# Latent scores of two heads at once in 64- and 32-row parts, and another order in the last projection tile

### What does this kernel compute?

```python
q_nope = _rms_norm(q[..., :MLA_NOPE_DIM], mla_q_nope_norm_g[l])          # 4 heads x 64
q_rope = _rotate(_rms_norm(q[..., MLA_NOPE_DIM:], mla_q_rope_norm_g[l]), ...)  # 4 heads x 32
k_nope = _rms_norm(kv[..., :MLA_NOPE_DIM], mla_k_nope_norm_g[l])         # 4 heads x 64
k_rope = _rotate(_rms_norm(kr, mla_k_rope_norm_g[l]), cos[None], sin[None])   # one, 32
sc = (jnp.einsum('bqhd,bkhd->bhqk', qn, k_nope, preferred_element_type=jnp.float32)
      + jnp.einsum('bqhr,bkr->bhqk', qr, k_rope, preferred_element_type=jnp.float32)) * scale
p = jax.nn.softmax(sc, axis=-1)
return jnp.einsum('bhqk,bkhe->bqhe', p.astype(v.dtype), v)
```

### What was edited?

The latent keys and queries are stored in another layout: the 64-wide parts of two heads lie above each other in 128 partitions, and the 32-wide rotary part is stored four times, at partitions 0, 32, 64 and 96 (queries: twice for each head). The scores of two latent heads are made in one go, in step 2 (maps 8 and 9) and in step 4 (maps 10 and 11), by four products of 64 rows and four of 32 rows; VectorE and ScalarE still take one map in each of the steps 2 to 5. In the last projection tile `up_kv` comes ahead of the keys' chunk, and `turn_mla` in the middle of the values' chunk. The gains of the latent queries and keys come by two more small loads.

```diff
         kT = L.take(DH, SEQ)
-        kmT = L.take(MH, SEQ)
+        knT = L.take(MH // 2, SEQ)
+        krT = L.take(SEQ)
+        L.at += SEQ
         V = L.take(NT, DH * DV)
         VM = L.take(NT, MH * MV)
...
-        qc, kc = L.take(MH, MQ), L.take(MH, MQ)
+        qc, kc = L.take(MH * P), L.take(3 * P)
         latT = L.take(3, P)
-        rt, rt2 = L.take(MH, ROPE), L.take(MH, ROPE)
+        rt, rt2 = (flat(qreg, 7 * SEQ + i * MH * ROPE, (MH, ROPE)) for i in range(2))
         qout = L.take(2 * HALF)
         wuq, wukv = L.take(2, MH * MQ), L.take(MH * P)
...
+        qcn, kcn = (a[:, 0:MH * NOPE].rearrange("p (h d) -> p h d", h=MH) for a in (qc, kc))
+        qcr = qc[:, MH * NOPE:MH * P].rearrange("p (h a r) -> p h a r", h=MH, a=2)
+        kcr = kc[:, MH * NOPE:3 * P].rearrange("p (g r) -> p g r", g=4)
...
+        def load_small(sp, layer):
+            sp.dma_start(cur[:, :], small[layer]).then_inc(s.cur_loaded, 16)
+            with nc.allow_non_contiguous_dma(reason="two columns of 64 gains"):
+                for h in range(2):
+                    sp.dma_start(gqk[h * NOPE:(h + 1) * NOPE, :],
+                                 small[layer, 0:NOPE, C_MQG:C_MKG + 1]).then_inc(s.cur_loaded, 16)
...
-            def project(c, odd):
+            def project(c, odd, rows=range(KD)):
                 c0, w = CHUNKS[c]
-                pe.wait_ge(s.proj_kept, kept.next())
-                for k in range(KD):
+                if rows[0] == 0:
+                    pe.wait_ge(s.proj_kept, kept.next())
+                for k in rows:
                     t = pe.matmul(PS[:, c * HALF:c * HALF + w], hT1[odd][:, k, :], win[:, k, c0:c0 + w],
                                   start=(k == 0), stop=(k == KD - 1))
-                t.then_inc(s.proj_full, 1)
+                if rows[-1] == KD - 1:
+                    t.then_inc(s.proj_full, 1)
...
-                for c, bank, full, src in ((ta, PA, s.ta_full, qc), (tb, PB, s.tb_full, kc)):
+                for c, bank, full, src, parts in ((ta, PA, s.ta_full, qc, 4), (tb, PB, s.tb_full, kc, 3)):
                     pe.wait_ge(c.sem, c.next())
-                    for h in range(MH):
-                        t = pe.transpose(bank[0:MQ, h * P:(h + 1) * P], src[:, h, :], ident)
+                    for j in range(parts):
+                        t = pe.transpose(bank[:, j * P:(j + 1) * P], src[:, j * P:(j + 1) * P], ident)
                     t.then_inc(full, 1)
...
-                    project(1, odd)
-                    up_kv()
-                    if not last:
+                    if last:
+                        up_kv()
+                        project(1, odd)
+                        project(2, odd, range(KD // 2))
+                        turn_mla()
+                        project(2, odd, range(KD // 2, KD))
+                    else:
+                        project(1, odd)
+                        up_kv()
                         turn_x()
-                    project(2, odd)
-                    turn_mla()
+                        project(2, odd)
+                        turn_mla()
...
-                        if u < DH:
-                            r = slice(64 * (m % 2), 64 * (m % 2) + 64)
-                            t = pe.matmul(S[m % 2][:, ks], q[r, u * P:(u + 1) * P], kT[r, u, ks],
-                                          start=True, stop=True)
-                        else:
-                            t = pe.matmul(S[m % 2][:, ks], q[0:MQ, u * P:(u + 1) * P], kmT[0:MQ, u - DH, ks],
-                                          start=True, stop=True)
+                        r = slice(64 * (m % 2), 64 * (m % 2) + 64)
+                        t = pe.matmul(S[m % 2][:, ks], q[r, u * P:(u + 1) * P], kT[r, u, ks],
+                                      start=True, stop=True)
...
+            def scores_mla(q, pair):
+
+                free_scores(2 * pair + 9, expd.k, biased.k)
+                at = HALF + pair * P
+                for half in range(2):
+                    ks = slice(half * HALF, (half + 1) * HALF)
+                    for h in range(2):
+                        r = slice(NOPE * h, NOPE * h + NOPE)
+                        pe.matmul(S[h][:, ks], q[r, at:at + P], knT[r, pair, ks], start=True, stop=False)
+                at += 2 * P
+                for h in range(2):
+                    for half in range(2):
+                        ks = slice(half * HALF, (half + 1) * HALF)
+                        r = slice((2 * h + half) * ROPE, (2 * h + half + 1) * ROPE)
+                        t = pe.matmul(S[h][:, ks], q[r, at:at + P], krT[r, ks], start=False, stop=True,
+                                      tile_position=((2 * h + half) * ROPE, 0))
                     t.then_inc(s.scores_ready, 1)
...
-                        if u <= 5:
+                        if u < 2:
                             scores(q, u + 2)
+                        if u in (2, 4):
+                            scores_mla(q, u // 2 - 1)
...
-                scaled(qout[0:MQ, HALF:2 * HALF], PA[0:MQ, :], der[0:MQ, MQS:MQS + 1]).then_inc(s.ta_free, 1)
+                scaled(qout[:, HALF:HALF + 2 * P], PA[:, 0:2 * P], der[:, MQS:MQS + 1])
+                scaled(qout[:, HALF + 2 * P:2 * HALF], PA[:, 2 * P:4 * P], MQ ** -0.5).then_inc(s.ta_free, 1)
...
-                    keep_projected(i, ORDER[1:4])
-                    if not last:
+                    if last:
+                        keep_projected(i, ORDER[1:3])
+                        roots(12)
+                        keep_projected(i, ORDER[3:4])
+                        keep_mla(i - 1)
+                        roots(NSTAT)
+                        keep_projected(i, ORDER[4:])
+                    else:
+                        keep_projected(i, ORDER[1:4])
                         keep_x(1 - odd)
-                    roots(12)
-                    keep_projected(i, ORDER[4:])
-                    keep_mla(i - 1)
-                    roots(NSTAT)
...
-                dve.tensor_tensor(kc[:, :, NOPE:MQ], over(rt[:, 0, :], MH), over(rt2[:, 0, :], MH),
+                dve.tensor_tensor(kcr, over(rt[:, 0, :], MH), over(rt2[:, 0, :], MH),
                                   ALU.add).then_inc(s.pj_normed, 1)
...
-                do(dve.tensor_tensor(qc[:, :, 0:NOPE], q[:, :, 0:NOPE], bc(st[:, 2, 0:4], NOPE), ALU.mult))
-                do(dve.tensor_tensor(kc[:, :, 0:NOPE], k[:, :, 0:NOPE], bc(st[:, 2, 8:12], NOPE), ALU.mult))
+                do(dve.tensor_tensor(qcn, q[:, :, 0:NOPE], bc(st[:, 2, 0:4], NOPE), ALU.mult))
+                do(dve.tensor_tensor(kcn, k[:, :, 0:NOPE], bc(st[:, 2, 8:12], NOPE), ALU.mult))
...
-                dve.tensor_tensor(qc[:, :, NOPE:MQ], rt[:, :, :], rt2[:, :, :], ALU.add).then_inc(s.mla_normed, 1)
+                dve.tensor_tensor(qcr, *(a.unsqueeze(2).broadcast_to([P, MH, 2, ROPE]) for a in (rt, rt2)), ALU.add).then_inc(s.mla_normed, 1)
...
-                keep(kmT[0:MQ, :, tok(i)], PB[0:MQ, :].rearrange("p (h t) -> p h t", h=MH), cur[0:MQ, C_MKG:C_MKG + 1])
+                dve.wait_ge(s.tb_full, tb.next())
+                dve.tensor_scalar(knT[:, :, tok(i)], PB[:, 0:2 * P].rearrange("p (c t) -> p c t", c=2), gqk[:, 1:2], None, ALU.mult)
+                dve.tensor_copy(krT[:, tok(i)], PB[:, 2 * P:3 * P]).then_inc(s.tb_free, 1)
+                mine.next()
```

More of the change, by code:

```diff
@@ L438, in program @@
         cf = sb("cf", [P, DH])
+        gqk = sb("gqk", [P, 2])
         slot = [wreg[:, 0:SLOT], wreg[:, SLOT:2 * SLOT], qreg[:, 0:SLOT], qreg[:, SLOT:2 * SLOT],
@@ L829, in scores @@
                         ks = slice(half * HALF, (half + 1) * HALF)
-                        if u < DH:
-                            r = slice(64 * (m % 2), 64 * (m % 2) + 64)
-                            t = pe.matmul(S[m % 2][:, ks], q[r, u * P:(u + 1) * P], kT[r, u, ks],
-                                          start=True, stop=True)
-                        else:
-                            t = pe.matmul(S[m % 2][:, ks], q[0:MQ, u * P:(u + 1) * P], kmT[0:MQ, u - DH, ks],
-                                          start=True, stop=True)
+                        r = slice(64 * (m % 2), 64 * (m % 2) + 64)
+                        t = pe.matmul(S[m % 2][:, ks], q[r, u * P:(u + 1) * P], kT[r, u, ks],
+                                      start=True, stop=True)
+                    t.then_inc(s.scores_ready, 1)
+            def scores_mla(q, pair):
[13 more added lines that the diff above has]
+                                      tile_position=((2 * h + half) * ROPE, 0))
                     t.then_inc(s.scores_ready, 1)
@@ L1056, in phase3 @@
                 idr.next()
-            pe.wait_ge(s.consts_loaded, 22)
+            pe.wait_ge(s.consts_loaded, 21)
             with pe.Fori(0, DEPTH) as layer:
@@ L1263, in _ @@
             act.sem_inc(s.ya_ready, 1)
-            act.wait_ge(s.consts_loaded, 22)
+            act.wait_ge(s.consts_loaded, 21)
             with act.Fori(0, DEPTH) as layer:
@@ L1285, in _ @@
```

(15 more changed lines are left out.)

### What does the profiler show before the change?

How to read it: one execution, slowest core, us unless ns; L and a number is a source line. 1 busy time by engine, 2 the same in 40 slices (tenths; PEclk the granted TensorE clock), 3 DMA queues, 4 the chain that set the end, 5 groups by cost and what they waited for, 6 DMA issues and landing times.

```text
span 2200.8 us, 35090 instructions
## 1 busy us (share of the span) xinstructions
PE 2001.4 (91%) x12392; PEld 1063.3 (48%) x12392; DVE 1102.1 (50%) x2291; ACT 543.5 (25%) x1010; POOL 226.2 (10%) x311
## 2 busy tenths in 40 slices
PE   5999988999999779999699999799999996999992
PEld 3555545666666533333155555456666663333330
DVE  3545556666666442323135554666666664323224
ACT  0212123343444211111111111334444441111110
POOL 0000001111111111111000000011111111112110
PEclk9999999999999989999899999899999997999996
DMA  6011031311121479999721210332111116999986
GB/s 246 39 38 56 21 134 49 116 58 57 65 68 48 178 293 403 383 405 393 290 98 73 91 62 19 125 125 76 58 57 57 57 56 261 361 396 396 390 342 265
DMA packets 90488, 368.97 MB, mean 168 GB/s; under 512 B 14208, under 2 KB 15488, under 8 KB 71936
## 3 DMA queue, kind: packets, MB, share of 16 engines
q1 hardware_dynamic: 71936, 312.47, 37.2%
q0 software_dynamic: 13824, 33.58, 3.9%
q10 hardware_dynamic: 4608, 21.37, 2.4%
HBM read 321.23 MB, written 62.91 MB: 175 GB/s over the span
## 4 chain that ended last, share of the span: by engine, by line
PE 70%; issue 11%; DMA 8%; DVE 8%; ACT 1%; POOL 1%; SPq 0%; DVEq 0%; POOLq 0%; ACTq 0%
PE PS L712 17%; PE PS L1006 11%; PE PS L904 9%; DMA work<-h_dram,work 6%; PE PS L1022 6%; PE PS L832 5%; PE PS L854 3%; PE PS L722 3%; PE PS L835 3%; PE PS L867 2%; PE PB L845 2%; PE PA L845 1%; DVE work L1512 1%; DMA qreg<-y_dram 1%; PE PA L995 1%
## 5 line engine op out<-in xcount | busy, mean ns | idle before, releaser
L1006 PE MATMUL PS<-wreg,work 128*32 128x512 f32 x1920 | 284.5, 596 | 0.0
L1307 DVE COPY work<-PB 128x512 f32<-128x512 f32 (+1 forms) x232 | 157.2, 678 | 245.5 <-PE PB L769 103.1
L712 PE MATMUL PS<-wreg 128*128 128x512 f32 (+2 forms) x640 | 237.9, 525 | 1.8 <-ACT wreg L1098 1.8
L904 PE MATMUL PS<-wreg,work 128*128 128x512 f32 x512 | 227.5, 598 | 0.7
L1006 PE MATMUL PS<-qreg,work 128*32 128x512 f32 x1152 | 227.7, 597 | 0.0
L1512 DVE CUSTOM_DVE_ANT_0 work<-PS,wreg 128x1024 f32<-128x1024 f32 x128 | 152.5, 1220 | 94.5 <-PE PS L832 94.3
L1167 ACT ACTIVATE work<-work,mn 128x1024 f32<-128x1024 f32 x128 | 146.8, 1148 | 183.7 <-DVE mn L1512 181.8
L712 PE MATMUL PS<-wreg,work 128*128 128x512 f32 (+2 forms) x480 | 178.3, 524 | 0.0
L712 PEld LDWEIGHTS PS<-wreg 128*128 128x128 f32 x640 | 118.6, 190 | 102.7 <-issue 88.0
L1006 PEld LDWEIGHTS PS<-wreg,work 128*32 128x32 f32 x1920 | 75.4, 110 | 174.1 <-issue 169.4
L1735 DVE TENSOR_TENSOR work<-work,PS 128x256 f32<-128x256 f32 x48 | 20.2, 421 | 269.9 <-ACT work L1241 269.9
(11 more groups left out here) (213 smaller groups left out, 2777.9 us busy)
## 6 DMA issues: line engine op xcount, KB each, us to landing
wreg<-in_w_gate SPq DMA_DIRECT2D x40, 1024.0 KB, 7.8
wreg<-in_w_up SPq DMA_DIRECT2D x40, 1024.0 KB, 11.4
wreg<-in_w_down SPq DMA_DIRECT2D x40, 1024.0 KB, 12.8
qreg<-in_w_gate SPq DMA_DIRECT2D x24, 1024.0 KB, 6.5
qreg<-in_w_up SPq DMA_DIRECT2D x24, 1024.0 KB, 9.0
qreg<-in_w_down SPq DMA_DIRECT2D x24, 1024.0 KB, 13.3
out<-work SPq DMA_DIRECT2D x32, 512.0 KB, 2.7
wreg<-in_alibi SPq DMA_DIRECT2D x16, 1024.0 KB, 5.5
```

The lines of the kernel that those rows point to most:

```text
L712: t = pe.matmul(PS[:, c * HALF:c * HALF + w], hT1[odd][:, k, :], win[:, k, c0:c0 + w], start=(k == 0), stop=(k == KD - 1))
L904: t = pe.matmul(OUT[half], catT[:, k, :], wo[:, k, half * HALF:(half + 1) * HALF], start=(k == 0), stop=(k == 5))
L1006: m = pe.matmul(GU[rows, :].rearrange("p (m n) -> p m n", m=2), gT[r][:, k, rows], gate_up_of(home(expert_in(t, b), g))[:, :, k, :], start ...
L1307: t = dve.tensor_copy(dst, src)
```

### How fast was the old version?

| | before |
|---|---|
| median time of 3 runs | 2203.16 us (2203.15 to 2203.23) |
| profiled execution: its time, its span | 2202.58 us, 2200.8 us |
| TensorE matmul busy | 2001.4 us, 91% |
| VectorE busy | 1102.1 us, 50% |
| ScalarE busy | 543.5 us, 25% |
| mean granted TensorE clock | 0.965 |
| one tile of phase 2, from one output projection to the next in the chain of waits (429.63 to 481.82) | 52.19 us |
| TensorE busy in 500 to 600 us (phase 2, layer 0) | 98.29 of 100 us |
| VectorE and ScalarE busy in the same stretch | 66.10 and 41.98 us |
| TensorE busy in 308 to 315 us (end of phase 1, layer 0) | 0.57 of 7 us |
| granted clock in 315 to 320 us | 0.50 |

### Faster or slower?

Slower: a run takes 1.6% more time than it did.

| | before | after |
|---|---|---|
| median time (runs) | 2203.15 us (4) | 2239.77 us (4), 2238.50 to 2239.95 |
| ratio to before, 95% interval | | 1.0165 (1.0148 to 1.0183) |
| span of the profiled execution | 2200.8 us | 2238.0 us |
| TensorE matmul busy | 2001.4 us | 2006.1 us |
| mean granted TensorE clock | 0.965 | 0.960 |

The change costs 36.6 us. TensorE's busy time has not fallen, though it runs less work at full clock. The chain of waits puts nearly all of the loss into the seven tiles that follow the first in each layer's phase 2. In layer 0 the kernel is 2.5 us behind at the first output projection and 17.8 us behind at the end of phase 2. In layer 1 it is 18.6 us behind at the first output projection that both lists show (1464.63 and 1483.23) and 35.5 us at the end (1817.59 and 1853.05). So 15.3 + 16.9 = 32.2 us come from 14 tiles.

What follows compares the result with a forecast made beforehand. TensorE was taken to set the pace in phase 2, with the second pair's hand-over chain hiding its saving. 2203.2 + 15 (attention tiles) - 11 (last projection tile) - 1.5 (transposes) + 1 (loads) = 2206, rounded to 2205 us; range 2189 to 2218.

Steps and rivals of the forecast that it cites:

- the chain of the second pair decides: Phase 2 tile: second pair's later hand-over delays maximum, exponential, copy and values' product about 1.0 us; TensorE's saving stays unseen.
- four row parts of 32 rows run side by side: Latent scores, phase 2: four row bands estimated at 0.11 us a matmul, so a pair takes 2.85 us.
- this saves 0.9 us of work a pair: Latent scores, phase 2: 2.85 us a pair and not 3.76, for 32 pairs 29 us of TensorE work less.
- starts where map 10's product starts now: Second pair, phase 2: waits for map 9's exponential until 466.05, so starts about 466.13, handing map 10 over about 469.1.
- The first attention tile of a layer: Phase 2: included in the 16 tiles at +1.0 us each, +15 us in all.
- The last projection tile at -11 us: End of phase 1: keys' product one chunk ahead, normed row about 5.5 us earlier, -11 us in two layers.
- One transpose less a tile at -1.5 us: TensorE: one transpose less in each tile gives -1.5 us in the sum.
- The two more loads at the start at +1 us: Kernel start: two more loads cost about 1 us.
- The sum: Whole kernel: 2203.2 + 15 - 11 - 1.5 + 1 = 2206 us, rounded down to 2205.

### Why was the prediction wrong?

The prediction gave 2205 us with a range of 2189 to 2218 us; 2239.77 us were measured. The main cause of the loss is the late hand-over of the second pair of latent maps in each tile. Its 64- and 32-row products must all end before VectorE can take the first maximum of the two: 3.09 us after their start, where the single 96-row map took 1.92 us. Maximum, exponential and ScalarE's copy follow in one chain of 3.07 us, and TensorE, with nothing left in that step but to turn the probabilities, stands idle for 2.08 us where it stood for 0.51. Of the 1.79 us by which a tile at full clock is longer, 1.17 us are this hand-over and 0.62 us the later start of the pair. What shows it: 1.87 us of further TensorE work in every later tile raised the time by 25.7 us when put ahead of the pair, to 2265.43 us, and lowered it by 8.8 us, to 2231.00 us, when put into that wait. A kernel with both maps of a pair in one step, but in 96-row products handed over one by one, had tiles of 52.91 us, against 52.19 before and 53.98 in the changed kernel: 0.72 us of the loss come from the place of the scores and 1.07 us from the parts.

The prediction saw this chain, and failed in three steps: it let the second pair start no later than map 10's product did before, it left the clock out, and it let the gain of the last projection tile reach the end whole. Step by step:

- That the chain of the second pair decides, and not TensorE's work: right. TensorE has 0.49 us less to do in a tile, and the tile is 1.7 to 1.8 us longer.
- That four row parts of 32 rows run side by side at 0.11 us a matmul, so that a pair takes 2.85 us: nearly right. Eight such matmuls added 1.07 us and not 0.86, and the pair took 2.98 us. The Trainium skill ("TensorEngine Tiling (Array Packing)", section "Theoretical Speedup") gives up to four times the rate for a contraction of 32 rows or fewer. The trace agrees with up to four: 0.13 us a matmul, against 0.44 us for a full one (16 in 6.97 us, from start to start).
- That this saves 0.9 us of work a pair: mis-sized. The two row spans of 1.88 us that were added overlap. Two 96-row maps in a row took 3.44 us, so the pair is 0.46 us shorter; by TensorE's busy time in a tile (50.88 against 51.36 us with 96-row pairs, 51.37 before) the saving is only 0.24 us a pair.
- That the second pair "starts where map 10's product starts now", since a wait of 0.9 us for the copies cancels the first pair's saving: failed. Counted from the start of the tile's output projection (429.63 before, 489.43 after), the second pair starts 0.62 us later (36.50 and 37.12 us). The waits ahead of it grew by 0.71 us (0.22 and 0.75 us, where there was one of 0.26), less than the forecast 0.9, but TensorE's work up to there fell by 0.09 us only. With the hand-over 1.17 us later after the start, the sum is 1.79 us, and the values' product is 1.79 us late (41.49 and 43.28 us), as much as the tile is longer. The forecast was +1.0 us a tile; measured at full clock were +1.73 us on average, so 24 us over the 14 later tiles.
- The clock was left out, and this is the step that is missing altogether. In 5 of the 14 tiles the granted clock fell after the wait of 2.08 us. In the one from 433.86 to 489.43 it was 0.57 over the 4 us behind the wait and the values' product took 3.62 us and not 1.97; such a tile took 1.6 us more, 8.0 us in all. With the wait filled down to 0.37 us, no tile was long. The Trainium skill ("TensorE: Matmul & The Clock Gate", section "HAM oscillation — how this bites in real kernels") tells of a kernel whose clock is gated again and again because TensorE waits about 3 to 5 us for DMA between groups of matmuls. The trace agrees in part: the low clock followed an idle stretch here too, but one of 2.08 us, and only in some tiles.
- The first attention tile of a layer was counted like the others, at +1.0 us. It costs more: from the first maximum with bias to the first output projection of layer 0 it took 53.86 us before (323.78 to 377.64) and 61.02 us after (319.12 to 380.14). In it the values' products of steps 3 and 5 both wait 2.08 us, where they waited 0.51, and in this execution both then run at the low clock: 3.48 and 3.59 us, where they took 2.05 and 1.97. In the two kernels with further work, which are the same up to there, the second ran at full clock (1.97 us) and the stretch took 59.03 and 59.23 us.
- The last projection tile at -11 us: right in its mechanism, too large in size. With the old scores the order measured -6.3 us, with the new ones -9.3 us. In layer 0 the first maximum came 4.0 us earlier with the order alone and 4.7 us with the whole change, and not 5.5; in both it waited for the load of the bias. In the two kernels with further work it waited for the first score product and came 5.2 and 4.5 us earlier, so the bias is not the only limit. The first attention tile then gives a part back: with the order alone 1.7 of 4.0 us were left at its first output projection.
- One transpose less a tile at -1.5 us: not seen. From the first projection row of the second tile to that of the last one in layer 0, six tiles later, it took 214.88 us before (67.04 to 281.92) and 215.40 us after (67.42 to 282.82), 0.52 us more.
- The two more loads at the start at +1 us: about right, 0.6 us; the long stretch of the first projection starts at 26.29 us and not at 25.72.
- The sum: its terms add up to 2206.7 us, and 16 tiles at +1.0 us to 16 and not 15 us. Both slips are small beside the 34.8 us between 2205 and 2239.77.

In all: +24 us for the later tiles, where 15 were forecast for all tiles, +8 us for the clock, of which nothing was forecast, and about +5 us from the rest (36.6 - 24 - 8), where the forecast had -11.5: the gain of the last projection tile is spent in the first attention tiles.

### What carries over to other kernels?

When TensorE feeds a chain of other engines, look at the time from the first matmul of a map to the signal that releases the next engine, not only at TensorE's sum: the two maps packed together here were both ready only at the end, and the first one came 1.17 us later. A step whose score product was moved to its neighbour no longer covers its wait; put other independent work there, since 1.87 us of it were free here. Time a saving from start to start of the next work, not from row spans, which overlap in a pipelined engine.

### What did the runs show of the hardware?

- An idle stretch of 2.08 us on TensorE, in a tile in which it is busy 94% of the time, was followed by the low clock in some tiles and not in others that look the same (5 of 14), at 1.6 us each; what decides between them is open; with 0.37 us of idle time left in that place, in none.
- 64-row matmuls of two maps run side by side although the program gives all four of the first map ahead of those of the second: eight in 1.99 us (L852), the same as when the program alternates the two heads (L864, 1.99 us). Four 96-row ones of one map take 1.72 us from start to start.
- Filling TensorE's wait with work that nobody reads made the kernel 8.8 us faster than leaving it idle.
